# Moving the adaLN products, the own-token sums and two gate tanhs inside a hybrid attention layer on eight cores

## The edit

From chunk 3 on, `columns(c + 1)` stands behind the third tile of chunk c, where `ada(c + 2)` stood; `ada(c + 2)` moves behind the sixth tile, where `columns(c + 2)` stood. `own_sums` moves from chunk 5 to behind the first tile of chunk 6, and `own_spread` from chunk 6 to behind the second tile of chunk 7. The two tanhs of the gate columns move on ScalarE from before `high(8)` to before `high(12)`, behind the copies of the queries, and their completion on VectorE behind the query arithmetic. Products with the values of the steps 0 and 1 are issued one in step 1 and one in step 2, and no longer both in step 2. Two filler products in the opening are gone.

```diff
@@ ScalarE
             swap_quarters(T_KS)
-            act.wait_ge(ng_ready, 1)
-            for h in range(2):
-                act.activation(gates[...], NG_BANK[...], ACT.Tanh, scale=0.5).then_inc(ng_tanh, 1)
             high(8)
             high(9)
             high(10)
@@
                    .then_inc(qfox_done, 1)
+            act.wait_ge(ng_ready, 1)
+            for h in range(2):
+                act.activation(gates[...], NG_BANK[...], ACT.Tanh, scale=0.5).then_inc(ng_tanh, 1)
             high(12)
@@ VectorE
             rope_sum(T_KC)
-            dve.wait_ge(ng_tanh, 2)
-            dve.tensor_scalar(gates[:, :], gates[:, :], 1.0, 0.5, ALU.add, ALU.mult).then_inc(gates_done, 1)
             dve.wait_ge(qfox_done, 2)
@@
             dve.tensor_tensor(q_n[:, :, :], qa[:, :, :], qb[:, :, :], ALU.add).then_inc(qnsa_done, 1)
+            dve.wait_ge(ng_tanh, 2)
+            dve.tensor_scalar(gates[:, :], gates[:, :], 1.0, 0.5, ALU.add, ALU.mult).then_inc(gates_done, 1)
@@ TensorE
             ada_half(0, 0)
-            keep_awake(2)
             pe.wait_ge(root_done, 1)
@@
                     if c == 2 and i == 0:
                         columns(3)
-                    if c + 2 < KD and i == 2:
+                    if c == 6 and i == 0:
+                        own_sums()
+                    if c == 7 and i == 1:
+                        own_spread()
+                    if 3 <= c < KD - 1 and i == 2:
+                        columns(c + 1)
+                    if c + 2 < KD and i == 5:
                         ada(c + 2)
-                    if c == 5 and i == 3:
-                        own_sums()
-                    if c == 6 and i == 3:
-                        own_spread()
-                    if c + 2 < KD and i == 5:
-                        columns(c + 2)
                 last.then_inc(split_used, 1)
@@
-                if s > N_NSA:
+                if s in (1, 2) or s > N_NSA:
                     values(s - 1)
                 elif s and s % 2 == 0:
                     values(s - 2)
                     values(s - 1)
```

More of the change, by code:

```diff
@@ L417, in _ @@
             swap_quarters(T_KS)
-            act.wait_ge(ng_ready, 1)
-            for h in range(2):
-                act.activation(gates[HD * h:HD * h + HD, :].rearrange("p (j g b) -> p g j b", j=2, g=2),
-                               NG_BANK[0:OWN, 0:24].rearrange("p (g j a b) -> p a g j b", g=2, j=2, a=2)[:, h], ACT.Tanh,
-                               scale=0.5).then_inc(ng_tanh, 1)
             high(8)
@@ L457, in _ @@
                    .then_inc(qfox_done, 1)
+            act.wait_ge(ng_ready, 1)
+            for h in range(2):
+                act.activation(gates[HD * h:HD * h + HD, :].rearrange("p (j g b) -> p g j b", j=2, g=2),
+                               NG_BANK[0:OWN, 0:24].rearrange("p (g j a b) -> p a g j b", g=2, j=2, a=2)[:, h], ACT.Tanh,
+                               scale=0.5).then_inc(ng_tanh, 1)
             high(12)
```

## The program it belongs to

```python
def hybrid_layer(x, c, ...):
    shift, scale, gate = jnp.split(jax.nn.silu(c) @ w_ada + b_ada, 3, axis=-1)
    h = rms_norm(x, g_pre) * (1.0 + scale[:, None, :]) + shift[:, None, :]
    proj = h @ w_in            # (512 x 1024) @ (1024 x IN_WIDTH)
    (fq, fk, fv, ff, fz, nq, kc, vc, ks, vs, kw, vw, ng, nz) = jnp.split(proj, offsets, axis=-1)
    log_f = jax.nn.log_sigmoid(ff + b_forget)
    y_fox = fox_attention(fq, fk, fv, log_f) * jax.nn.silu(fz)      # 8 heads of 64
    kc_c = nsa_compress(apply_rope(kc), w_cmp_k1, w_cmp_k2, pe_cmp_k)
    vc_c = nsa_compress(vc, w_cmp_v1, w_cmp_v2, pe_cmp_v)
    gates = jax.nn.sigmoid(ng)                                      # 3 for each of 8 heads
    y_nsa = nsa_attention(apply_rope(nq), kc_c, vc_c, apply_rope(ks), vs,
                          apply_rope(kw), vw, gates) * jax.nn.silu(nz)
    y = jnp.concatenate([y_fox, y_nsa], axis=-1) @ w_out
    return x + gate[:, None, :] * rms_norm(y, g_post)
```

## Baseline

| | us |
|---|---|
| median of 3 runs | 174.56 (174.32 to 175.22) |
| the profiled execution: its own time | 174.08 |
| its span, slowest core (all cores) | 172.2 (170.8 to 172.2) |
| PE busy | 158.5 (92%) |
| DVE busy | 92.0 (53%) |
| ACT busy | 65.5 (38%) |
| POOL busy | 49.3 (29%) |

### Its profile

One profiled execution on the slowest core, in us unless ns is written; L12 is line 12 of the kernel. 1 busy time (PEld: TensorE's weight loads), 2 busy tenths in 40 slices (PEclk: granted clock), 3 DMA queues, 4 the chain that ended last, 5 costly groups with the idle time before them and its releaser, 6 DMA issues.

```text
span 172.2 us, 3143 instructions; the slowest of 8 cores (170.8 to 172.2 us)
## 1 busy us (share of the span) xinstructions
PE 158.5 (92%) x1217; PEld 113.6 (66%) x1217; DVE 92.0 (53%) x188; ACT 65.5 (38%) x129; POOL 49.3 (29%) x44
## 2 busy tenths in 40 slices
PE   6777799999899999969999999989999999999990
PEld 6553666666576784358789888668787876546650
DVE  0332954756554569948891026896792467115412
ACT  3140431333322158154222154459737252235020
POOL 3003444432242303299983050323242000000001
PEclk9999999999999999999999999999999999999996
DMA  4999999999999995999657385033843899995001
GB/s 75 249 300 301 357 330 330 310 292 301 283 356 334 346 329 195 252 253 317 241 157 192 92 293 187 0 124 122 300 143 111 241 263 314 346 330 219 0 4 63
DMA packets 15135, 39.83 MB, mean 231 GB/s; under 512 B 3088, under 2 KB 3600, under 8 KB 15120
## 3 DMA queue, kind: packets, MB, share of 16 engines
q1 hardware_dynamic: 14832, 39.51, 72.8%
q10 hardware_dynamic: 288, 0.11, 0.4%
HBM read 39.35 MB, written 0.26 MB: 230 GB/s over the span
## 4 chain that ended last, share of the span: by engine, by line
PE 42%; issue 24%; DMA 13%; POOL 7%; SPq 6%; DVE 3%; ACT 2%; POOLq 0%; DVEq 0%; ACTq 0%
DMA raw<-in_ada 13%; PE bank L881 8%; PE bank L883 8%; PE bank L882 8%; PE bank L1024 4%; POOL B L283 4%; POOL w_lo L343 3%; SPq L299 3%; PE bank L905 3%; PE bank L1073 2%; PE bank L984 2%; SPq L293 2%; PE bank L1182 2%; PE bank L1208 1%; PE bank L1227 1%
## 5 line engine op out<-in xcount | busy, mean ns | idle before, releaser
L343 POOL TENSOR_TENSOR w_lo<-raw,w_hi 128x768 fp32r<-128x768 f32 (+2 forms) x24 | 36.7, 1536 | 55.9 <-ACT w_hi L387 55.8
L881 PE MATMUL bank<-w_hi,h_hi 128*128 128x264 f32 (+1 forms) x64 | 23.0, 359 | 1.6 <-POOL w_lo L343 1.6
L387 ACT ACTIVATE w_hi<-raw 128x768 fp32r<-128x768 f32 (+2 forms) x24 | 16.5, 698 | 18.9 <-DMA raw<-in_w 16.0
L881 PE MATMUL bank<-h_hi,w_hi 128*128 128x512 f32 x52 | 21.7, 417 | 0.0
L882 PE MATMUL bank<-w_lo,h_hi 128*128 128x264 f32 (+1 forms) x64 | 21.6, 338 | 0.0
L883 PE MATMUL bank<-w_hi,h_lo 128*128 128x264 f32 (+1 forms) x64 | 21.6, 337 | 0.0
L883 PE MATMUL bank<-h_hi,w_lo 128*128 128x512 f32 x52 | 20.5, 394 | 0.0
L882 PE MATMUL bank<-h_lo,w_hi 128*128 128x512 f32 x52 | 20.4, 392 | 0.0
L1024 PE MATMUL bank<-raw,h_own 128*64 128x512 f32 x64 | 16.1, 608 | 0.0
L881 PEld LDWEIGHTS bank<-w_hi,h_hi 128*128 128x128 f32 x64 | 12.1, 189 | 4.3 <-POOL w_lo L343 2.5
L495 ACT ACTIVATE pT<-bank 128x512 f32<-128x512 f32 x12 | 7.2, 598 | 18.4 <-PE bank L1208 18.3
(11 more groups left out here) (204 smaller groups left out, 259.7 us busy)
## 6 DMA issues: line engine op xcount, KB each, us to landing
raw<-in_ada SPq DMA_DIRECT2D x16, 512.0 KB, 13.9
raw<-in_wq SPq DMA_DIRECT2D x8, 512.0 KB, 14.6
raw<-in_gate SPq DMA_DIRECT2D x8, 512.0 KB, 3.8
raw<-in_wz SPq DMA_DIRECT2D x8, 512.0 KB, 7.5
raw<-in_wo SPq DMA_DIRECT2D x8, 512.0 KB, 9.7
raw<-in_w SPq DMA_DIRECT2D x8, 384.0 KB, 13.1
raw<-in_w2nd SPq DMA_DIRECT2D x8, 260.0 KB, 9.0
raw<-in_fv SPq DMA_DIRECT2D x8, 256.0 KB, 5.0
```

The source lines that it names most:

```text
L343: pool.tensor_tensor(w_lo[:, s, 0:w], raw[:, UNIT[u] % NRAW, 0:w], w_hi[:, s, 0:w].bitcast(F32), ALU.subtract).then_inc(split_done, 1)
L387: act.activation(w_hi[:, n % NSPLIT, 0:w], raw[:, UNIT[u] % NRAW, 0:w], ACT.Copy).then_inc(hi_done, 1)
L881: pe.matmul(dst, l_hi, r_hi, start=start, stop=False)
```

## Timing with the edit

The edit saved 0.52% of the run time.

The changed kernel takes 173.63 us (median of 22 executions, 173.07 to 175.38) against 174.87 us for the kernel before in the same runs; the ratio is 0.9948 with a 95% interval of 0.9927 to 0.9969. It is faster by about 0.9 us (0.5 to 1.3 us), where 2.1 us were forecast; the time of 173.63 us lies in the stated range. Ratios in this document leave out the executions in which the cores of one die were slowed, so they are not the quotient of the two medians, which is 0.9929 here, a gain of 1.2 us and still inside the interval.

The account below looks back on a forecast made before the run. The prediction took TensorE to bound the kernel, busy for 158.5 of 172.2 us. Its terms, 1.5 + 0.5 + 0.4 - 0.3, summed to 2.1 us gained, so 172.4 us, with 171.3 to 174.2 as the range.

Parts of the forecast that it names:

- TensorE bounds the kernel, and only its waits can be gained: Whole kernel: TensorE is busy 158.5 of 172.2 us, so only its idle time can be gained, without opening new waits.
- The late tanhs free the 1.6 us wait for the first low part: 1.5 us: First w_lo of the second weights: ScalarE goes on at once, GpSimd starts near 72.0 us, 1.5 us gained.
- The later own tokens eat 2.6 us of ScalarE's 4: ScalarE's swaps, with the spread in chunk 7: start near 64.5 and not 61.94 us, eating 2.6 of 4 us idle.
- The block inputs move forward equally with GpSimd's start: GpSimd's block inputs, for which TensorE waits later: they come earlier by as much as GpSimd starts earlier, some 1.5 us.
- VectorE and GpSimd run into each other: Late own tokens delay swaps and rope work 2.6 us; TensorE waits, about 175.5 us; slower by over 0.5%: chance 0.08.
- Single value products: 0.5 us: Value products of step 0 fill TensorE's 0.5 us wait for negm: 0.5 us gained.
- The adaLN order: 0.4 gained, 0.3 lost: Chunks: later adaLN products save at most 0.4 of 1.3 us weight waits; chunk 7 loses 0.3 us until h_lo ends.
- The fillers: nothing: Opening: the two fillers ran while TensorE waited for weights anyway, so removing them gains nothing.

## Looking back

### Why the change gave 0.9 us and not 2.1 us

The main cause: the spread of the own root had been moved into chunk 7. By it the own tokens and ScalarE's swaps came 2.6 us later, counted from the first own-token product, and of the 2.2 us that the stage could have lost only 1.0 us were left. With the spread at the end of chunk 6 and all else as changed, the kernel took 172.41 us against 174.75 us for the kernel before (ratio 0.9854, 0.9793 to 0.9916), where the change as it stands has 0.9948 (0.9927 to 0.9969). With that spread alone put into chunk 7 of an otherwise early order, the stage from the first own-token product to the first hidden product went from 17.9 to 19.1 us. The forecast knew of the 2.6 us and still had 1.5 us for this stage; what it missed is that GpSimd's block inputs, for which TensorE waits at the hidden products (the first of the compression), would come only 1.0 us earlier, because VectorE's late work lengthens GpSimd's.

**TensorE bounds the kernel, and only its waits can be gained.** Right. Its busy time is 159.7 us of 171.6, and the stages that became shorter did so by the waits told below.

**The late tanhs free the 1.6 us wait for the first low part: 1.5 us.** Right. The wait is gone on all eight cores, and from the first own-token product to the query transposes it takes 13.9 us and not 15.4 us.

**The later own tokens eat 2.6 us of ScalarE's 4.** Right. The first swap began at 65.16 us on a core that was 0.6 us late, so at 64.6 us in the time of the kernel before, where it had begun at 61.94 us and 64.5 us were forecast.

**The block inputs move forward equally with GpSimd's start.** This is the step that failed. GpSimd's start did move 1.5 us, counted from the first own-token product, as forecast. But the four low parts then took 5.73 us and not 5.28 us, so the block inputs B began only 1.1 us earlier, and their end, which TensorE waits for, came 1.0 us earlier (they took 6.58 us and not 6.51 us). TensorE came to the hidden products 1.5 us earlier: its wait for B, 0.4 us in the kernel before, which the forecast had left out, grew to 1.0 us, and 0.5 us of the 1.5 went back. With own sums, spread and adaLN order put back, B ended 1.5 us before TensorE came for it, and the stage gained 2.2 us over the kernel before (20.1 to 17.9 us) and not 1.0 us.

**VectorE and GpSimd run into each other.** That was named as the way to a slower kernel and put at nothing in the sum. The collision is there, and it is what lengthened the low parts. In the changed kernel VectorE's rope sum runs beside them, and the third low part begins while it does:

```profile
74.66 0.98 DVE L634 TENSOR_TENSOR k<-k,t_swap 128x512 f32<-128x512 f32 x1
75.05 1.76 POOL L343 TENSOR_TENSOR w_lo<-raw,w_hi 128x520 fp32r<-128x520 f32 x1
```

In the kernel before, the rope sum was over before the first low part began, and the third took 1.32 us:

```profile
72.02 0.69 DVE L634 TENSOR_TENSOR k<-k,t_swap 128x512 f32<-128x512 f32 x1
75.94 1.32 POOL L343 TENSOR_TENSOR w_lo<-raw,w_hi 128x520 fp32r<-128x520 f32 x1
```

Over all kernels and cores profiled here, the low part that began while this sum ran took 1.74 to 1.78 us (48 cores), and the others of the first three 1.28 to 1.32 us. With the adaLN products, own sums and spread moved and the tanhs left in their old place, GpSimd began as early as before, and yet its four low parts took 5.74 us and the stage 20.5 us and not 20.1 us. With the tanhs late and the spread early the low parts were lengthened too (to 5.51 us), but B was then done ahead of TensorE. A second trace of the collision: in the changed kernel the completion of the gates on VectorE, 128x12 elements, takes 1.27 us beside GpSimd's low parts:

```profile
77.02 1.27 DVE L664 TENSOR_SCALAR gates<-gates 128x12 f32<-128x12 f32 x1
```

In the kernel before, where it ran ahead of the low parts, it took this:

```profile
72.74 0.17 DVE L656 TENSOR_SCALAR gates<-gates 128x12 f32<-128x12 f32 x1
```

The Trainium skill, "SBUF — State Buffer", section "Who interferes with whom", says that VectorE's tensor_scalar in a two-port mode and GpSimd take a shared pair of ports for a whole instruction while the other is blocked; by that rule such a small instruction waits for the one that runs on GpSimd, and the trace agrees with 1.27 against 0.17 us.

**Single value products: 0.5 us.** Nearly right: the 0.5 us wait for negm in the native heads is gone, and the stage from native to forgetting scores took 32.7 us and not 33.2 us; before rounding the gain is 0.4 us.

**The adaLN order: 0.4 gained, 0.3 lost.** Both terms are there and cancel. The wait for h_lo at chunk 7 is 0.4 us on every core. The wait for w_ada within the chunks was 0.46 us on the slowest core of before, but not the same on all: the chunks took 44.3 to 45.3 us there, the longest on the core that began them first (18.6 us), the shortest on one of the two that began them last (20.2 us), and with the change 45.0 to 45.1 us on all. So a middle core gained nothing, and a core that begins late and had no such wait lost up to 0.7 us, as far as two executions can be compared core by core. Put into the kernel before together with the later own sums, and without the rest, it made it 0.5% slower (ratio 1.0054, 1.0020 to 1.0088). The order itself does no harm once its wait is filled: with the spread moved to the end of chunk 6, where it runs in the wait for h_lo, the chunks took 44.5 us, as with the old order and the late tanhs.

**The fillers: nothing.** Open to wrong. In the body they change nothing. But in the kernels that have them 10 of 512 cores (three kernels, the executions that enter the ratios) had a mean granted clock under 0.98, in those without them 39 of 432 (five kernels); under 0.99 it was 147 and 159. The time is the slowest of eight cores. Two comparisons put the price at about 0.0025 of the time, 0.4 us (0.9948 against 0.9922 with the fillers put back, and 1.0025 with them taken out of the kernel before), and neither is clear of its interval. This, with the cores that begin late, may be the difference between the 1.3 us that the body of a middle core gained and the 0.9 us of the measured time; but the interval of that time reaches to 1.3 us, so the difference may also be noise. It is not shown.

Summed as measured: 1.5 - 0.5 + 0.4 + 0 = 1.4 us for the body of a middle core (the median of the eight; 1.3 us by its start and end), and 0.9 us for the slowest, where 2.1 us were forecast. The block inputs are the largest single term of that difference. (174.56 less 2.1 is 172.5 and not 172.4 us; it changes nothing here.)

### What to carry to other kernels

When an instruction of an in-order engine is made to run earlier, list every later product that waits for the same engine, and check that each moves as far as its reader does: the first wait may be gone and a part of it reappear behind the next hand-over. Look also at what a second engine will run beside it at the new time: here the same low part took 1.76 us and not 1.32 us. A small product that only hands a value on, as the spread does, belongs into a wait of TensorE as early as its operands allow, not where TensorE is free of waits; here one line moved forward by two tiles was worth 1.8 us of a core's body, more than the 1.3 us of the whole change. And a wait is to be read on several cores: one that only early cores have is no gain for the slowest.

### What the runs showed of the hardware

The granted clock of TensorE falls to half in the opening of some cores, another set in each execution. Core 6 of the changed kernel from 6 us on, in stretches of 2 us (length, busy time and instructions of PE, PEld, DVE, ACT and POOL, the granted clock, the DMA share and GB/s):

```profile
6.00:8.00 2.00, 0.80 (x9) 0.61 (x12) 0.52 (x3) 0.63 (x1) 0.00 (x0) 1.00 0.97 231
8.00:10.00 2.00, 1.36 (x20) 0.90 (x19) 1.46 (x5) 0.59 (x1) 0.00 (x0) 0.90 0.99 291
10.00:12.00 2.00, 2.00 (x21) 1.36 (x21) 0.79 (x2) 0.74 (x3) 0.00 (x0) 0.50 0.98 272
12.00:14.00 2.00, 2.00 (x27) 1.42 (x29) 0.00 (x0) 0.56 (x1) 0.00 (x0) 0.75 0.88 295
14.00:16.00 2.00, 1.36 (x24) 0.38 (x22) 1.23 (x9) 0.00 (x0) 0.28 (x1) 1.00 0.93 335
```

The engine was busy for 0.80 and then 1.36 of 2 us before and while the clock fell from 1.00 to 0.50, that is from 2.4 to 1.2 GHz, and it rose again while the engine was busy throughout. The Trainium skill, "TensorE: Matmul & The Clock Gate", section "What's actually happening", describes these two levels and that they follow how busy the engine has been; the rows agree. The removed fillers stood near 15 us, behind most of the falls that the profiled executions show, so how two small products bear on the number of cores with a low mean clock stays open. The profiled executions show where those cores differ: three of the 40 cores without the fillers stood at half clock for 6.8 us on end (8.4 to 15.2 us on two of them, 15.4 to 22.2 us on the third), and their mean clock was 0.977 to 0.979; none of the 24 cores with the fillers did, and their stretches were half as long.
